# Norm sums with tokens on partitions, gate and up side by side in the third block, and one gather for two experts

**Trace summary.** The page is one execution under the profiler, slowest core; times in us unless marked ns, Lnnn a source line. Parts: engine busy times, 40 slices in busy tenths (PEclk is TensorE's granted clock), DMA queues, the critical chain, the costliest instruction groups (busy, mean ns, idle before and its releaser), DMA issues.

```text
span 2504.3 us, 39200 instructions
## 1 busy us (share of the span) xinstructions
PE 2336.6 (93%) x16960; PEld 1647.5 (66%) x16960; DVE 1069.3 (43%) x2010; ACT 416.0 (17%) x977; POOL 174.6 (7%) x131
## 2 busy tenths in 40 slices
PE   6999999799999987899998989999988789999997
PEld 4444453388884455578886577887866677777775
DVE  3586453678882027834512655441434420000002
ACT  2311241100000011611001031100331211111111
POOL 0210210134330000000000000000011000000000
PEclk9999999899999998999999999999998889999998
DMA  8444332054544321048873226894531248888883
GB/s 304 144 141 154 139 98 68 34 181 155 181 145 115 108 104 44 1 162 280 295 214 109 101 68 228 280 277 139 177 135 37 86 150 305 310 311 309 305 313 121
DMA packets 305672, 427.47 MB, mean 171 GB/s; under 512 B 11539, under 2 KB 166706, under 8 KB 305258
## 3 DMA queue, kind: packets, MB, share of 16 engines
q1 hardware_dynamic: 301456, 419.79, 49.5%
q10 hardware_dynamic: 4058, 5.35, 0.7%
HBM read 423.88 MB, written 1.13 MB: 170 GB/s over the span
## 4 chain that ended last, share of the span: by engine, by line
PE 86%; DVE 9%; ACT 1%; DMA 1%; issue 1%; ACTq 0%; POOL 0%; SPq 0%; DVEq 0%; POOLq 0%
PE banks L561 73%; PE banks L751 3%; DVE mem L1536 2%; DVE mem L1539 2%; PE banks L570 1%; PE banks L1358 1%; ACT mem L2436 1%; PE banks L855 1%; DVE mem L1532 1%; DVE mem L1974 1%; PE banks L890 1%; PE banks L1207 1%; PE banks L634 1%; DVE mem L1602 1%; DVE mem L2028 1%
## 5 line engine op out<-in xcount | busy, mean ns | idle before, releaser
L561 PE MATMUL banks<-mem 128*64 128x256 f32 (+4 forms) x12912 | 1899.2, 359 | 61.3 <-ACT mem L2436 42.1
L561 PEld LDWEIGHTS banks<-mem 128*128 128x128 f32 (+3 forms) x12912 | 1332.2, 149 | 613.6 <-issue 390.9
L1536 DVE SCALAR_TENSOR_TENSOR mem<-mem 128x512 f32<-128x512 f32 (+5 forms) x596 | 436.0, 764 | 19.2 <-ACT mem L2436 9.9
L2436 ACT ACTIVATE mem<-mem 128x256 f32<-128x256 f32 (+8 forms) x441 | 194.5, 489 | 813.8 <-DVE mem L1536 552.3
L1536 DVE SCALAR_TENSOR_TENSOR mem<-banks,mem 128x256 f32<-128x256 f32 (+7 forms) x258 | 133.6, 543 | 438.1 <-PE banks L561 345.8
L2436 ACT ACTIVATE mem<-banks 128x128 f32<-128x128 f32 (+5 forms) x328 | 126.9, 413 | 1074.0 <-PE banks L561 778.4
L1539 DVE TENSOR_TENSOR mem<-mem,banks 128x256 f32<-128x256 f32 (+2 forms) x88 | 42.2, 480 | 600.7 <-ACT mem L2436 573.9
L1539 DVE TENSOR_TENSOR mem<-banks,mem 128x256 f32<-128x256 f32 (+4 forms) x214 | 89.3, 418 | 118.1 <-PE banks L561 61.6
L1539 DVE TENSOR_TENSOR mem<-mem 128x256 f32<-128x256 f32 (+12 forms) x235 | 93.5, 406 | 35.9 <-ACT mem L2436 24.3
L570 PE MATMUL banks<-mem 128*128 128x128 f32 (+5 forms) x408 | 68.8, 308 | 40.0 <-DMA mem<-in_gdn_conv_w 12.7
L570 PEld LDWEIGHTS banks<-mem 128*128 128x128 f32 (+5 forms) x408 | 52.0, 159 | 66.2 <-issue 21.6
(11 more groups left out here) (175 smaller groups left out, 880.1 us busy)
## 6 DMA issues: line engine op xcount, KB each, us to landing
mem<-in_ada_w SPq DMA_DIRECT2D x96, 1024.0 KB, 9.8
mem<-in_moe_w_gate_up SPq DMA_DIRECT2D x64, 1024.0 KB, 10.0
mem<-in_ffn_w_in SPq DMA_DIRECT2D x44, 1024.0 KB, 7.0
mem<-in_moe_w_down SPq DMA_DIRECT2D x48, 768.0 KB, 4.9
mem<-in_moe_w_gate_up SPq DMA_DIRECT2D x32, 768.0 KB, 8.8
mem<-in_ffn_w_out SPq DMA_DIRECT2D x32, 704.0 KB, 6.8
mem<-in_ffn_w_gate_up SPq DMA_DIRECT2D x22, 1024.0 KB, 6.4
mem<-in_ab_w_in SPq DMA_DIRECT2D x16, 1024.0 KB, 7.3
```

The lines of the kernel that those rows point to most:

```text
L561: ins = nc.tensor.matmul(o, lhsT, rhs, start=start, stop=stop)
L1536: return V.scalar_tensor_tensor(out=o, in0=a, scalar=sc, in1=b, op0=op0, op1=op1)
L2436: ac = lambda o, i, f, **k: nc.scalar.activation(o, i, f, **k)
```

**Old kernel.**

| | before |
|---|---|
| median of 3 runs | 2504.42 us (2502.53 to 2505.0) |
| the profiled execution | 2506.09 us, span 2504.3 us |
| TensorE matmul busy | 2336.6 us, 93% of the span |
| VectorE busy | 1069.3 us, 43% |
| ScalarE busy | 416.0 us, 17% |
| expert stage, 2070 to 2470 us | TensorE busy 398.23 of 400 us, granted clock 1.00, DMA share 0.86, 303 GB/s |
| last 26 us | TensorE busy 12.05 us, granted clock 0.77 |

**Task.**

```python
def rms_norm(x, w):                       # 8 times in the layers, once at the end
    y = x * lax.rsqrt(jnp.mean(x * x, axis=-1, keepdims=True) + EPS)
    return y * w

def moe_ffn(h, w_router, w_gate_up, w_down):
    ...
    logits = t @ w_router
    top_val, top_idx = lax.top_k(logits, 2)
    top_w = jax.nn.softmax(top_val, axis=-1)
    combine = ...                         # (tokens, 8), two weights per row are not zero
    for e in range(8):                    # w_gate_up[e]: 1024 x 2816, w_down[e]: 1408 x 1024
        gt, up = jnp.split(t @ w_gate_up[e], 2, axis=-1)
        y_e = (jax.nn.silu(gt) * up) @ w_down[e]
        out = out + combine[:, e:e + 1] * y_e
```

**Patch.** Three parts. The norm's matmuls swap their operands: the squares are the stationary matrix, and a column of ones moves, so that the sums stand with tokens on partitions in 2 or 4 columns. Scale, reciprocal and root work on these few columns, and a matmul with the identity spreads each back over all partitions in PSUM, where VectorE reads it. In the third block of an expert, gate and up of the first 64 tokens stand in the two column halves with 384 columns each, and both panels are held for it. A gather picks the tokens of two experts at once, 192 columns. The block sums on GpSimd in the first feed-forward part wait for the normed tokens instead of the first scaled block.

```diff
             def norm_sum(width, src=hT, added=True):
-                m = c["nsq"]
+                m, tiles = c["nsq"], width // P
                 if added:
                     await_("norm_added", "nadd")
+                nc.tensor.matmul(PS[3][:, 0:tiles], const("ones", (HD, P)), const("ident", (HD, P))[:, 0:tiles], start=True, stop=True)
                 for k in (0, 7) if added else range(KD):
                     if k or not added:
                         pe.wait_ge(s["norm_squared"], m.n + k + 1)
-                    last = nc.tensor.matmul(PS[3][:, 0:width], const("ones"), src[:, k, 0:width], start=k == 0, stop=k == KD - 1)
+                    for i in range(tiles):
+                        last = nc.tensor.matmul(PS[3][:, i:i + 1], src[:, k, i * P:(i + 1) * P], const("ones")[:, 0:1],
+                                                start=False, stop=k == KD - 1, skip_group_check=True)
                 last.then_inc(s["sum_ready"], 1)
                 m.n += KD
+
+            def norm_spread(width):
+                await_("norm_rooted", "rooted")
+                for i in range(width // P):
+                    nc.tensor.matmul(PS[6 + i // 2][:, i % 2 * P:i % 2 * P + P], rstd[:, i:i + 1].to_broadcast([P, P]), ident,
+                                     start=True, stop=True).then_inc(s["norm_spread"], 1)
...
                 norm_sum(T2, added=False)
                 for _ in range(2):
                     ada(0)
+                norm_spread(T2)
...
                 def gather():
                     await_("picks_ready", "picks")
-                    for half in range(2):
+                    for pair in range(4):
                         bank = moved_item()
-                        for b in range(4):
-                            k = half * 4 + b
+                        for b in range(2):
+                            k = pair * 2 + b
                             for t in range(2):
-                                last = nc.tensor.matmul(bank[:, b * CAP:(b + 1) * CAP], h_tok[:, t, k * P:(k + 1) * P],
+                                last = nc.tensor.matmul(bank[:, b * 2 * CAP:(b + 1) * 2 * CAP], h_tok[:, t, k * P:(k + 1) * P],
                                                         pick[:, t, :], start=t == 0, stop=t == 1)
...
+                def first_beside(e, wg, wu):
+                    bank = PS[0]
+                    for k in range(8):
+                        for g, w in enumerate((wg, wu)):
+                            last = mm(bank[g * HD:(g + 1) * HD, 0:3 * P], own(e, k, 0, HD), w[:, k, :], k == 0, k == 7)
                     return last
...
                     bank, tok = moved_item(), e_tok[:, n // 2 % 2 ^ 1, :]
-                    turn(bank[:, 0:P], tok[:, 0:P])
-                    r = P if q < 2 else HD
-                    turn(bank[:, P:P + r], tok[0:r, P:L])
+                    if q < 2:
+                        turn(bank[:, 0:P], tok[:, 0:P])
+                        turn(bank[:, P:L], tok[:, P:L])
+                    else:
+                        for b in range(3):
+                            nc.tensor.transpose(bank[:, b * HD:(b + 1) * HD], e_third[HD:P, b * P:(b + 1) * P], ident[HD:P, HD:P])
...
                             pe.wait_ge(s["gu_taken"], c["gu"].next())
-                            first_half(e, q, 0, w)
+                            if q == 2:
+                                wu = panel(8, 3 * P, beside=True)
+                                first_beside(e, w, wu).then_inc(s["gu_ready"], 1)
+                            else:
+                                first_half(e, 0, w)
...
                             rest(e, q, 0, w)
-                            w = panel(8, width)
-                            first_half(e, q, 1, w).then_inc(s["gu_ready"], 1)
-                            rest(e, q, 1, w).then_inc(s["gu_ready"], 1)
+                            if q < 2:
+                                wu = panel(8, T2)
+                                first_half(e, 1, wu).then_inc(s["gu_ready"], 1)
+                            rest(e, q, 1, wu).then_inc(s["gu_ready"], 1)
                             if q == 0 and e:
                                 put_back(e - 1, done)
-                        if e < NE - 1:
+                        if e % 2 and e < NE - 1:
                             gathered = gather()
                         turn_acts(2, c["gu"].n)
...
             def norm(par, which, weight, parts, final=False, between=()):
                 await_("sum_ready", "sum")
-                mean(PS[3], parts * L, D)
+                tiles = 2 * parts
+                link(scale(rstd[:, 0:tiles], PS[3][:, 0:tiles], 1.0 / D, EPS))
+                V.reciprocal(rstd[:, 0:tiles], rstd[:, 0:tiles]).then_inc(s["norm_meaned"], 1)
...
-                await_("rstd_ready", "rstd")
+                dve.wait_ge(s["norm_spread"], c["spread"].n + 2)
                 for k in range(KD):
                     for j in range(parts):
+                        if k == 0 and j:
+                            dve.wait_ge(s["norm_spread"], c["spread"].n + tiles)
...
-                        stt(hT[:, k, t], xT[:, k, t], g, rstd[:, t], ALU.mult, ALU.mult).then_inc(s["scaled"], 1)
+                        stt(hT[:, k, t], xT[:, k, t], g, PS[6 + j][:, 0:L], ALU.mult, ALU.mult).then_inc(s["scaled"], 1)
...
-                pool.wait_ge(s["scaled"], scaled + 1)
+                pool.wait_ge(s["h_ready"], scaled + blk.width // 32)
```

More of the change, by code:

```diff
@@ L210, in build @@
             "att_scored", "att_maxed", "att_exped", "att_normed", "att_turned", "att_copied", "att_out", "att_taken",
-            "norm_squared", "norm_added",
+            "norm_squared", "norm_added", "norm_meaned", "norm_rooted", "norm_spread",
             "g_rows_ready", "g_stored", "g_spread", "g_masked", "g_decayed", "g_cols_turned", "g_cols_ready", "g_end_ready", "g_summed", "g_logs", "g_grown", "g_keyed",
@@ L398, in build @@
         e_tok = work(1152, 2, 3 * P)
+        e_third = work(1920, 3 * P)
         e_silu = work(2816, 2, T2)
@@ L405, in build @@
         h_tok = work(7168, 2, D)
-        h_own = work(9216, 2, KD, CAP)
-        pick = work(10752, 2, CAP)
+        h_own = work(14592, 2, KD, 2 * CAP)
+        pick = work(9216, 2, 2 * CAP)
         pick_half = work(10944, 2, 2 * HD)
@@ L554, in _ @@
                                       "score", "exp", "turn", "o", "ret", "inv", "acc", "moved", "picks", "nsq", "nadd")}
-            c["root"] = Count()
-            c["root"].n = 1
+            c["root"], c["rooted"] = Count(), Count()
             fresh, held = [0], [0]
@@ L1040, in _ @@
                 norm_sum(L, squares_t)
+                norm_spread(L)
                 ffn(L, 1)
@@ L1363, in turn_picks @@
                 def turn_picks():
+                    await_("picks_ready", "picks")
                     bank = moved_item()
@@ L1369, in turn_picks, with own, first_half @@
                     last.then_inc(s["moved_ready"], 1)
-                def first_half(e, q, i, w):
+                def own(e, k, first, end):
+                    return h_own[:, e // 2 % 2, k, e % 2 * CAP + first:e % 2 * CAP + end]
+                def first_half(e, i, w):
                     bank = PS[0]
@@ L1375, in first_half @@
                         for g in range(2):
-                            n = L if q < 2 or g == 0 else P
-                            last = mm(bank[g * HD:(g + 1) * HD, i * L:i * L + n], h_own[:, e % 2, k, 0:HD], w[:, k, g * L:g * L + n],
-                                      k == 0, k == 7)
+                            last = mm(bank[g * HD:(g + 1) * HD, i * L:(i + 1) * L], own(e, k, 0, HD), w[:, k, g * L:(g + 1) * L], k == 0, k == 7)
+                    return last
+                def first_beside(e, wg, wu):
[3 more added lines that the diff above has]
+                            last = mm(bank[g * HD:(g + 1) * HD, 0:3 * P], own(e, k, 0, HD), w[:, k, :], k == 0, k == 7)
                     return last
@@ L1385, in rest @@
                         for g in range(4 if q < 2 else 3):
-                            last = mm(bank[g * 32:g * 32 + 32, i * P:(i + 1) * P], h_own[:, e % 2, k, HD:CAP],
+                            last = mm(bank[g * 32:g * 32 + 32, i * P:(i + 1) * P], own(e, k, HD, CAP),
                                       w[:, k, g * P:(g + 1) * P], k == 0, k == 7)
@@ L1424, in _ @@
                         for q in range(3):
-                            width = T2 if q < 2 else 3 * P
-                            w = panel(8, width)
+                            w = panel(8, T2 if q < 2 else 3 * P)
                             if q == 0:
@@ L1513, in _ @@
             c = {n: Count() for n in ("ada", "gu", "out", "proj", "sum", "rstd", "scaled", "dve", "act", "pe", "score", "exp",
-                                      "turn", "o", "fa", "inv", "step", "st", "ot", "silu", "masked", "pair", "panels", "astep", "nsq")}
```

(63 more changed lines are left out.)

**Outcome.** About level: a run takes 0.42% less time than it did.

The changed kernel takes 2494.64 us (median of 6 runs, 2489.88 to 2498.26), against 2504.41 us before: ratio 0.9958, 95% interval 0.9947 to 0.9969. That is faster by 10 us where 26 were forecast, and above the range (2467 to 2489). The profiled execution took 2489.88 us (span 2488.1), the fastest of the six, while that of the kernel before was 1.7 us slower than its median; so the traces show 16 us of gain and not the typical 10.

The account below looks back on a forecast made before the run. The prediction took TensorE to set the pace in the expert stage. Experts 17.7 us, less 2 for bunched loads, plus norms 10.5 us, make 26 us gained: about 2478 us, range 2467 to 2489; faster 0.92, same 0.05, slower 0.03.

Parts of the forecast that it names:

- the late release: Experts: both panels of the third block are given back late and the next loads bunch, costing 2 us in all.
- expert parts: Expert stage: gate and up side by side plus gathering for two gain 17.7 us together, before 2 us off for bunched loads.
- strongest way to the slower side: Expert stage: the ring empties, each of eight experts waits a whole panel, about 5.5 us, 44 in all; slower 0.03.
- The two panels side by side: Third block of each expert: two first halves, 7.34 us, become one 5.5 us pass; 1.8 us per expert, 14.7 in all.
- small term: Each expert: a fourth transpose adds 0.18 us, 1.5 us in all.
- The gather for two: Expert stage: eight gathers at 3.81 us become four at 5.5 us each; 30.5 becomes 22, gaining 8.5 us.
- A wait of about 1.0 us: Four experts without a gather between the last rest and the transposes wait 1.0 us each, 4 us in all.
- The norms: All norms: a nearly free reciprocal, less the exposed table load and added spreading matmuls; together 10.5 us gained.
- five narrow norms: Narrow norms: 0.7 us gained at each of five.
- table load of 1.28 us: Norms: the square root's table load after the last square, hidden before, then limits the chain.
- The first norm: Runs beside weight loads; it and the last norm, whose weight loads double, gain 1 us for both.
- The second norm: One of two wide norms, each forecast to gain 3 us.

**Why the prediction was wrong by 17 us.**

**Main cause: the late release.** Weight panels pass through a ring of four slots, and a slot is loaded again once it is given back. The prediction knew that the third block's two panels, gate and up, would both be given back late and that the next loads would bunch, and it put 2 us on that. This term was mis-sized: in the profiled execution TensorE waits 16.9 us for weight panels in the expert stage, about 2 us per expert, where before the change it waited for almost none. Giving the gate panel back at the first matmul after its last use, and changing nothing else, brought the kernel from 2494.64 to 2474.34 us; holding the panel until the down projection in the old third block, with no other change, cost 17.8 us (2506.6 against 2488.77 us). The norm part alone, with the experts as before, takes 2494.66 us. So the expert parts are worth 20.3 us with the early release (2494.66 against 2474.34 us), where 17.7 were forecast for their work, and nothing as they were built: the hold gave all of it back. The prediction's strongest way to the slower side, a ring so empty that each expert waits for a whole panel, 5.5 us, named the right mechanism at more than twice its size.

The prediction gives no working for the 2 us. The mean share of DMA, 0.86 in the stage, looks like room, and in the kernel before the queue stood still for 4.8 us ahead of a down projection without a wait behind it. But there three panels were loaded ahead of the down projection, one of them in a slot that the gate panel had left. With gate and up both held, two were loaded: the third of the four down panels was asked for 0.65 us after the down projection had started and not 9.9 us ahead of it. It then shared the queue with the fourth and with the gate panel that the next expert needs first, and this one took 12.32 us from issue to use.

**The two panels side by side: right in work.** Forecast were 5.5 us for a pass that replaces two of 3.67 us; it took 5.38 us. Only its small term was wrong: four transposes instead of three were to take 0.18 us more for each expert, and the stretch of transposes at the end of an expert fell from 1.42 to 1.30 us.

**The gather for two: right.** Forecast 5.5 us, measured 5.47 us; only the first of the four gathers, at a granted clock of 0.65, took 8.34 us (the first one before: 6.17 us at 0.59). A wait of about 1.0 us was forecast at the experts that have no gather ahead of their transposes; 0.71 us came, and 0.21 us for ScalarE behind it. With the panel released early, two experts take 109.4 us (2106.36 to 2215.72 us) instead of 114.8: 2.7 us less for each, where work and waits were forecast to leave 2.2.

**The norms: right in sum, and by luck.** Forecast were 10.5 us. The trace shows 11.4 us (13.1 ahead of the experts, 1.7 lost at the last norm), and the norm part alone measured 10.2 us. But a loss and a gain that were not in the sum cancelled each other:

- The five narrow norms and the third wide one brought 6.3 us together (13.1 - 6.8), forecast 6.5; in six other traces with the same norms this stage gained 4.7 to 13.6 us, so one trace does not prove the term. At a narrow norm the table load of 1.28 us does end the wait for the square root, as forecast: after the last square it now runs longer than the rest of the sum and the tiny reciprocal.
- The first norm lost 5.2 us where it and the last were forecast to gain 1 together. Its sum became 64 matmuls of one column, each with a weight load of its own, and took 9.5 us instead of 7.1, and the two modulation panels behind it took 11.3 instead of 7.2 us, at a granted clock of 0.76 instead of 1.00. Issuing the matmuls that spread the roots ahead of these panels did not bring it back. What lengthened the sum is the clock: 38 of its matmuls took 4.00 us at 1.00, and then 20 took 4.00 us at 0.50. At the first pace all 64 would take about 6.7 us (an estimate from these rows), less than the sum before. Why the clock fell while TensorE was busy was not tested.
- The second norm gained 12.0 us (from -5.2 to 6.8) where 3 were forecast: the reciprocal of 3.35 us, which the forecast had, and 8.4 us of scaling, which it had not. Its 16 scalings took 14.77 us before, beside GpSimd's block sums, and 6.36 us after. Starting those sums early again left them at 6.36 us, so what helped is that one input now comes from PSUM. The trace of before had the row: 14.77 us for 16 scalings that take 6.42 us at the third norm.

**The chance.** Faster was given 0.92, and faster it is, by 0.4%, which is what the norms bring by themselves; the range was too low because one term was eight times its estimate.

**What to carry to other kernels.**

Where weights come through a ring, price a changed release by the slots: when does each come free, how many panels are loaded ahead by then, and which load is needed first afterwards; neither a mean DMA share nor the idle time of the queue told it here. A step that reads two panels at once should give each back at its own last use and not with the pair. When a sum comes out right, look at its terms one by one all the same: here an unforeseen loss of 5.2 us and a gain of 12.0 us in place of 3 hid behind a norm total that fitted.

**What the runs showed of the hardware.**

- VectorE with both inputs in SBUF took turns with GpSimd: one scaling of 128x256 came through about every 2.48 us while GpSimd's additions of 2.40 to 2.52 us ran, 14.77 us for 16; with one input in PSUM they took 0.40 us each beside the same additions, 6.36 us for 16. The Trainium skill, "SBUF — State Buffer", section "Who interferes with whom", says that a VectorE instruction with two SBUF inputs contends with a GpSimd instruction that reads SBUF, and one with at most one SBUF input, outside the 2-port modes, does not. The two traces agree, 14.77 against 6.36 us.
- Matmuls of one moving column kept TensorE busy for 9.50 of 9.50 us by the records, and yet the granted clock fell from 1.00 (2.4 GHz) to 0.50 (1.2 GHz) in the middle of them; in the last norm's sum it was 0.50 for all of 6.99 us. In the first norm's sum with 512 moving columns it was 1.00, in the last one's with 256 columns 0.68. So the narrow sum gained nothing where eight blocks are added one after the other: 6.99 us against 5.41 at the last norm.
- Loads that were asked for together took longer to land, each of them: halves of 1 MB of gate and up landed after 10.0 us in the median before, and after 12.7 us in the changed kernel, while the DMA queues moved the same bytes. With the old third block it was 10.4 us, and 12.8 us with the gate panel held in it; with the early release in the changed kernel 10.0 us.
